# Adding each expert block to the residual on chip, inside the block loop, in place of a scatter table in HBM

## The chip, the cores and the metric

One core of a Trainium2 chip. The metric is the device time of one execution in microseconds (us), the median over the runs. Inputs, weights and outputs lie in HBM and are float32; every matmul is a float32 matmul, which the profile shows as two instructions on TensorE, each with a weight load of its own.

## The reference, cut to what matters

One layer of a hybrid decoder over 512 prompt tokens and 64 sample tokens (8 sequences of 8): modulation, a pooling group and a block-sparse attention group, an output projection, then a mixture of experts. The change touches the last part alone, and there the way in which the experts' rows come back to the tokens:

```python
def _routed_experts(x, expert, weight, w_gate, w_up, w_down):
    ...
    xr = x[row_tok].reshape(n_blocks, ROW_BLOCK, D)

    def expert_block(args):
        xb, e = args
        return (jax.nn.silu(xb @ w_gate[e]) * (xb @ w_up[e])) @ w_down[e]

    yr = lax.map(expert_block, (xr, blk_e)).reshape(n_blocks * ROW_BLOCK, D)
    contrib = yr[dest].astype(jnp.float32) * w_s[:, None]
    return jax.ops.segment_sum(contrib, tok_s, num_segments=N)
...
    x = x + gt2 * _hier_moe(h2, w_group, b_group, w_expert, b_expert, w_gate, w_up, w_down)
```

Every one of the 576 tokens goes to two of 32 experts (D = 1024, 512 hidden columns), and the two results are added with weights, scaled by the gate gt2 of the modulation and added to the residual x.

## The kernel before, in words

The kernel has one program per engine, tied by semaphores. Attention and projections fill the first 540 us. Then tokens are routed, the normed tokens are stored row by row in the table h2d in HBM, and the expert stage begins. Routed rows are cut into blocks of 64 rows of one expert; there are at least 32 blocks, two per turn of a loop (p is 0 or 1), and 32 in the run shown.

A block holds two halves of a token's 1024 columns in the two halves of the 128 partitions: partitions 0 to 63 carry columns 0 to 511 of its 64 rows, partitions 64 to 127 columns 512 to 1023. Per block:

- SyncE (load_expert, L342) loads w_gate, w_up and w_down of the next but one block, 2 MB each, into one of two sets of buffers, each as soon as TensorE is done with what lay there (semaphores gate_done, gate_up, down).
- POOL (pool_expert, L475) gathers rows of h2d for a later block (L455) and scatters the block's result Yo to the table y2 in HBM (L491), to rows by token and choice.
- TensorE (pe_expert, L1554) runs gate and then up (L1563: 8 k-steps, two 64-column halves side by side, 256 columns), turns the next block's rows (turn_rows, L1550), turns the product of silu(gate) and up (L1573), and runs down (L1584: 512 columns).
- ScalarE (L801 to L809) takes the silu of gate's bank after up is done (L804), copies the turned product to SBUF (L806) and the turned rows (L809).
- VectorE (dve_expert, L1154) multiplies silu and up (L1156) and copies down's bank to Yo (L1160), in bank 4 or 5 by turns.

Ahead of the loop POOL clears a tile of zeros (L437), from which SyncE fills y2, 4 x 576 rows of 512 floats (L360); POOL clears the two gather buffers (L462, L463). The weights of choices stand both per token (wts) and per block row (wtab). The last block of all is not scattered: VectorE builds a one-hot tile spread_last (L1166: a row's token, times the row's weight), and TensorE multiplies Yo with it, which gives the block's part of all 576 tokens at once, features in partitions (L1598 for the prompt, four pairs of 64 rows by 128 columns over 512 columns; L1603 for the 64 sample tokens). VectorE adds these to the residual xP and xS, scaled by gt2 (L1190; L1181 and L1184). After the last scatter y2 is read back (L380), ScalarE weighs the first choice (L816), VectorE adds the second (L1175), TensorE turns the sums in 40 transposes (L1616), VectorE adds them to the residual (L1206), and SyncE writes the output as the parts get ready (L385, L387).

The order on every engine is the program's own, written out by hand; the semaphores final (adds to the residual), c_turned (joins done), y_out and spread_ready (Yo and the one-hot written) carry the change's order.

Of the kernel before, what the change touches and what calls it, by code (L numbers as in the profile page):

```python
# [47 lines left out]
def build_kernel(nc, d, o):  # L48
# [4 lines left out]
    with ctx:  # L53
# [3 lines left out]
        def sem(name):  # L57
# [68 lines left out]
        y2 = nc.dram_tensor("y2", (4 * NT, 512), f32, kind="Internal").ap()  # L126
# [12 lines left out]
            "listed_rows", "weights_listed", "weights_summed", "last_spread", "list_staged", "list_cleared", "x_turned", "xT_ready", "gate_done", "gate_up", "count_ready", "silu_ready", "act_ready", "a_turned",  # L139
            "aT_ready", "down", "y_out", "weighted", "combined", "c_turned", "final", "stored",  # L140
# [4 lines left out]
        y_back = [sem(f"y_back{i}") for i in range(TT)]  # L145
        y_scat = [sem(f"y_scattered{i}") for i in range(2)]
# [70 lines left out]
        first = rms2[0:1, :]  # L217
# [16 lines left out]
        six = [topi[:, 2 + i:3 + i] for i in range(2)]  # L234

        spread_last = big[:, 5120:5120 + NT]
        count2 = big[:, 5120 + NT:5120 + 2 * NT]
        join_bank = [[B[6], B[7]], [B[4], B[5]], [B[2], B[3]], [B[6], B[7]], [B[4], B[5]]]
        NJ = 10
        wtab = big[:, 5120 + 2 * NT:5120 + 2 * NT + MAXBLK]  # L240
        last_two = topf[:, 0:2]
        zeros = uxr[:, 0:512]
        yb = [[ring[:, (2 * i + j) * 1024:(2 * i + j + 1) * 1024] for j in range(2)] for i in range(TT)]
        yc = [ring[:, (2 * TT + i) * 1024:(2 * TT + 1 + i) * 1024] for i in range(2)]
# [19 lines left out]
        def _(sp):  # L264
# [83 lines left out]
            for i, w in enumerate((wg, wu, wd)):  # L348
# [24 lines left out]
            sp.wait_ge(y_scat[0], 16 * n_pair + 16)  # L373
            sp.wait_ge(y_scat[1], 16 * n_pair)
            sp.sem_inc(s["settle"], 1)
            for t in range(TT):
                r = min(128, NT - 128 * t)
                for k in range(2):
                    a = 2 * (k * NT + 128 * t)
                    sp.dma_start(yb[t][k][0:r, :], y2[a:a + 2 * r, :].rearrange("(p h) n -> p (h n)", h=2))\  # L380
                        .then_inc(y_back[t], 16)
            yT = o["yT"].rearrange("(k p) t -> p k t", p=128)
            for t in range(TT - 1):
                sp.wait_ge(s["final"], NJ + KT * (t + 1))
                sp.dma_start(yT[:, :, 128 * t:128 * t + 128], xP[:, :, 128 * t:128 * t + 128]).then_inc(s["stored"], 16)  # L385
            sp.wait_ge(s["final"], NJ + KT * (TT - 1) + 2)
            sp.dma_start(yT[:, :, NP:NT], xS[:, :, :]).then_inc(s["stored"], 16)  # L387
# [8 lines left out]
        def _(pool):  # L396
# [40 lines left out]
            pool.memset(zeros, 0.0).then_inc(s["zeroed"], 1)  # L437
            pool.wait_ge(s["zeroed"], 5)
# [5 lines left out]
            pool.tensor_scalar(spread_last[:, 0:64], C["iota"], 2.0, C["half"], ALU.mult, ALU.add).then_inc(s["placed"], 1)  # L444
            pool.wait_ge(s["placed"], 5)
            for j in range(NT // 64):
                pool.tensor_scalar(count2[:, 64 * j:64 * j + 64], spread_last[:, 0:64], 128.0 * j + 2, None, ALU.add)\
                    .then_inc(s["placed"], 1)

            pool.wait_ge(s["count_ready"], 1)  # L450
            n_last = pool.value_load(nint[0:1, 3 + NOV:4 + NOV], min_val=NE // 2 - 1, max_val=MAXBLK // 2 - 1)
# [11 lines left out]
            pool.memset(Xg[1], 0.0).then_inc(s["list_cleared"], 1)  # L463
            pool.wait_ge(s["listed_rows"], 1)
            pool.wait_ge(s["list_cleared"], 2)
# [6 lines left out]
            for p in range(2):  # L472

                pool.dma_start(first[:, 2 * p:2 * p + 2], d["consts"][p:p + 1, 0:2]).then_inc(y_scat[p], 16)
            def pool_expert(i, p, last):  # L475
                q = 1 - p
                pool.wait_ge(gathered[q], 16 * i + 16 * (p + 1))
                stage(gix[q][:, :], tblS[:, 0, ds(2 * i + (p + 3), 1)], 4 * i + (2 * p + 4))
# [3 lines left out]
                if last:  # L482
                    return
# [11 lines left out]
            pool.wait_ge(s["filled"], 32)  # L495
            with pool.Fori(0, n_last) as i:
                for p in range(2):
                    pool_expert(i, p, False)

            pool.tensor_copy(last_two[:, 0:1], tblS[:, 0, ds(2 * n_last + 1, 1)]).then_inc(s["last_spread"], 1)  # L500
            pool.tensor_copy(last_two[:, 1:2], wtab[:, ds(2 * n_last + 1, 1)]).then_inc(s["last_spread"], 1)
            pool_expert(n_last, 0, False)
            pool_expert(n_last, 1, True)


# [78 lines left out]
        def _(act):  # L584
# [226 lines left out]
            for t in range(TT):  # L811
                r = min(128, NT - 128 * t)
                act.wait_ge(y_back[t], 32)
                if t >= 2:
                    act.wait_ge(s["c_turned"], NJ + 2 * t - 2)
                act.activation(yc[t % 2][0:r, :], yb[t][0][0:r, :], ACT.Copy, scale=wts[0:r, 0, t:t + 1])\  # L816
                    .then_inc(s["weighted"], 1)


        @block.vector  # L820
        def _(dve):
# [315 lines left out]
            then(dve.tensor_copy(tblS[:, 1, 0:MAXBLK], scat))  # L1137
# [14 lines left out]
            then(dve.tensor_copy(wtab, B[3][:, 0:MAXBLK]))  # L1152
            n_last = dve.value_load(nint[0:1, 3 + NOV:4 + NOV], min_val=NE // 2 - 1, max_val=MAXBLK // 2 - 1)
# [7 lines left out]
            with dve.Fori(0, n_last) as i:  # L1161
                for p in range(2):
                    dve_expert(i, p)
            dve.wait_ge(s["last_spread"], 2)
            dve.wait_ge(s["placed"], 14)
            dve.tensor_scalar(spread_last, count2, last_two[:, 0:1], last_two[:, 1:2], ALU.is_equal, ALU.mult)\  # L1166
                .then_inc(s["last_spread"], 1)
            for p in range(2):
                dve_expert(n_last, p)

            def combine(t):
                r = min(128, NT - 128 * t)
                dve.wait_ge(y_back[t], 32)
                dve.wait_ge(s["weighted"], t + 1)
                dve.scalar_tensor_tensor(yc[t % 2][0:r, :], yb[t][1][0:r, :], wts[0:r, 1, t:t + 1], yc[t % 2][0:r, :],  # L1175
                                         ALU.mult, ALU.add).then_inc(s["combined"], 1)
            def join_sample(f, bank, need):
                add = part[:, 0:4 * NS].rearrange("p (k b q) -> p k b q", k=4, b=NB)
                if need is not None:
                    dve.wait_ge(s["final"], need)  # L1180
                then(dve.tensor_tensor(  # L1181
                    add, bank.rearrange("p k (b q) -> p k b q", b=NB),
                    modT[:, 5 * KT + 4 * f:5 * KT + 4 * f + 4, 1:NSEQ].unsqueeze(3).to_broadcast([128, 4, NB, NQ]), ALU.mult))
                dve.tensor_tensor(xS[:, 4 * f:4 * f + 4, :], xS[:, 4 * f:4 * f + 4, :],  # L1184
# [523 lines left out]
```

## Time and profile before

| | |
|---|---|
| median of 3 runs | 1106.88 us (1105.16 to 1109.57) |
| the profiled execution, whole | 1105.24 us |
| its span, first to last instruction | 1103.3 us |
| mean granted TensorE clock | 0.956 |
| TensorE busy | 895.2 us (81%) |
| VectorE busy | 325.6 us (30%) |
| ScalarE busy | 318.6 us (29%) |
| POOL busy | 118.0 us (11%) |
| DMA | 413.08 MB, mean 374 GB/s |

PE is TensorE's matmuls, PEld its weight loads, DVE VectorE, ACT ScalarE, SP SyncE. Times count from the span's start. The ends of matmuls are modelled, so differences between starts are safer than durations. In a line of the timeline the bracket has the idle time before the group and what ended it.

### The profile page before, as it was taken

The numbers are of one execution on the slowest core, as the hardware profiler recorded it, in microseconds if no ns is written. First come the engines' busy times: TensorE is split into PE (matmuls) and PEld (weight loads), VectorE is DVE, ScalarE is ACT, GpSimd is POOL, SyncE is SP. The second block draws the span as 40 slices with busy tenths as digits, with TensorE's granted clock in tenths as the row PEclk, the third lists the DMA queues.
The fourth block names the chain that finished last, engine by engine and source line by source line (L and its number), as shares of the span: only waits on it lengthen the run. The fifth ranks groups of instructions, "written<-read, shape, count | busy, mean of one in ns | idle before, by whom it ended". The sixth has DMA issues, their size and how long they took to land. (4 is left out here: it accounts for less than half of the span.)

```text
span 1103.3 us, 19436 instructions
## 1 busy us (share of the span) xinstructions
PE 895.2 (81%) x7120; PEld 457.0 (41%) x7120; DVE 325.6 (30%) x732; ACT 318.6 (29%) x983; POOL 118.0 (11%) x184
## 2 busy tenths in 40 slices
PE   5679999998977888889857997777787777777774
PEld 2224535353434435343534554344344434443443
DVE  0442232263666584525472100000000000000008
ACT  3222615362546456343631111111111011111111
POOL 0000112000000000000322211111111111111110
PEclk9889999998989999989986999999999999999996
DMA  9999999999699986799895999999999999999976
GB/s 371 417 404 391 354 395 401 394 370 383 208 391 393 345 302 221 248 389 339 329 405 210 427 425 425 426 426 428 424 428 428 425 427 426 428 425 426 425 301 193
DMA packets 110149, 413.08 MB, mean 374 GB/s; under 512 B 16539, under 2 KB 21276, under 8 KB 94850
## 3 DMA queue, kind: packets, MB, share of 16 engines
q1 hardware_dynamic: 101026, 391.15, 89.8%
q10 hardware_dynamic: 3712, 11.82, 2.8%
q0 software_dynamic: 5344, 9.26, 2.2%
q8 instruction: 38, 0.62, 0.2%
q14 instruction: 29, 0.24, 0.1%
HBM read 400.02 MB, written 20.20 MB: 381 GB/s over the span
## 5 line engine op out<-in xcount | busy, mean ns | idle before, releaser
L1563 PE MATMUL bank<-ring,big 128*64 128x256 f32 x2048 | 235.7, 384 | 72.7 <-DMA ring<-in_w_up 42.3
L1563 PEld LDWEIGHTS bank<-ring,big 128*64 128x64 f32 x2048 | 149.0, 138 | 171.6 <-DMA ring<-in_w_up 54.1
L1584 PE MATMUL bank<-ring,big 128*64 128x512 f32 x512 | 116.9, 598 | 15.2 <-ACT big L806 15.2
L804 ACT ACTIVATE big<-bank 128x256 f32<-128x256 f32 x32 | 12.3, 385 | 387.4 <-PE bank L1563 387.4
L1156 DVE TENSOR_TENSOR big<-big,bank 128x256 f32<-128x256 f32 x32 | 13.5, 421 | 297.8 <-ACT big L804 297.8
L625 ACT ACTIVATE big<-bank 128x256 f32<-128x256 f32 x128 | 47.9, 380 | 149.2 <-DVE big L889 142.1
L1301 PE MATMUL bank<-ring,part 128*32 128x512 f32 x512 | 71.2, 643 | 10.5 <-ACT big L625 10.5
L889 DVE TENSOR_TENSOR big<-bank,cst 128x512 f32<-128x512 f32 x64 | 44.0, 688 | 99.1 <-PE bank L1301 98.7
L1309 PE MATMUL bank<-ring,big 128*16 128x128 f32 x2048 | 71.2, 282 | 0.3
L643 ACT ACTIVATE big<-big,ebias 128x256 f32<-128x256 f32 x128 | 63.4, 499 | 15.9 <-DVE ebias L914 15.9
L1160 DVE COPY big<-bank 128x512 f32<-128x512 f32 x32 | 22.1, 692 | 150.9 <-PE bank L1584 150.9
L1584 PEld LDWEIGHTS bank<-ring,big 128*64 128x64 f32 x512 | 34.2, 136 | 77.3 <-issue 54.6
L455 POOL DMA_INDIRECT big<-h2d,topi x35 | 36.9, 1053 | 263.1 <-PE bank L1550 260.6
L1329 PE MATMUL bank<-cst,big 128*128 128x128 f32 x256 | 42.7, 295 | 21.1 <-ACT big L643 20.9
L1309 PEld LDWEIGHTS bank<-ring,big 128*16 128x16 f32 x2048 | 51.8, 99 | 13.2 <-issue 11.3
L1395 PE MATMUL bank<-hP,wbuf 128*128 128x512 f32 x128 | 57.0, 598 | 0.0
L1329 PEld LDWEIGHTS bank<-cst,big 128*128 128x128 f32 x256 | 29.9, 149 | 40.4 <-ACT big L643 29.6
L491 POOL DMA_INDIRECT y<-big,topi x31 | 31.8, 1025 | 138.8 <-DVE big L1160 138.8
L892 DVE TENSOR_REDUCE bmax<-big 128x2 f32<-128x512 f32 x64 | 43.9, 686 | 2.2
L441 POOL TENSOR_SCALAR hP<-hP,modT 128x512 f32<-128x512 f32 x8 | 12.4, 1565 | 229.3 <-DVE hP L1007 229.3
L1395 PEld LDWEIGHTS bank<-hP,wbuf 128*128 128x128 f32 x128 | 23.7, 190 | 31.8 <-issue 30.1
L633 ACT ACTIVATE big<-bank 128x256 f32<-128x256 f32 x64 | 24.1, 376 | 29.9 <-PE bank L1329 29.7
(304 smaller groups left out, 994.5 us busy)
## 6 DMA issues: line engine op xcount, KB each, us to landing
ring<-in_kT SPq DMA_DIRECT2D x256, 256.0 KB, 7.5
ring<-in_v SPq DMA_DIRECT2D x256, 256.0 KB, 7.6
ring<-in_w_gate SPq DMA_DIRECT2D x32, 2048.0 KB, 27.4
ring<-in_w_up SPq DMA_DIRECT2D x32, 2048.0 KB, 27.6
ring<-in_w_down SPq DMA_DIRECT2D x32, 2048.0 KB, 27.3
ring<-in_w_ada SPq DMA_DIRECT2D x12, 2048.0 KB, 14.0
ring<-in_w_in SPq DMA_DIRECT2D x4, 2048.0 KB, 25.7
wbuf<-in_w_in SPq DMA_DIRECT2D x3, 2048.0 KB, 9.9
```

The costliest lines, as they stand in the source:

```text
L455: pool.indirect_dma_start(Xg[p], None, h2d, bass.IndirectOffsetOnAxis(gix[p][:, :], 0), bounds_check=2 * NT - 1, oob_is_err=False).then_in ...
L491: pool.indirect_dma_start(y2, bass.IndirectOffsetOnAxis(six[p][:, :], 0), Yo[p], None, bounds_check=4 * NT - 1, oob_is_err=False)\
L625: ins = act.activation(unused[2 * (c % 4) + n], B[c % 2][:, BLK * n:BLK * (n + 1)], ACT.Copy, accum_out=gsum[:, 2 * c + n:2 * c + n + 1])
L643: act.activation(L[:, BLK * n:BLK * (n + 1)], L[:, BLK * n:BLK * (n + 1)], ACT.Exp, bias=ebias[:, n:n + 1], accum_out=esum[:, n:n + 1]).th ...
L889: dve.tensor_tensor(L[:, CH * c:CH * (c + 1)].rearrange("p (n k) -> p n k", n=2), sc, jb, ALU.add)\
L892: ins = dve.tensor_reduce(bmax[:, 2 * c:2 * c + 2], L[:, CH * c:CH * (c + 1)].rearrange("p (n k) -> p n k", n=2), AX.X, ALU.max)
L1301: last = pe.matmul(B[c % 2][32 * j:32 * j + 32, :], qst[:, j, :], kslot[c][:, :, j, :], start=True, stop=True)
L1309: last = pe.matmul(B[4][32 * j:32 * j + 16, 0:128], PT[:, t, 16 * j:16 * j + 16], rhs, start=t == 0, stop=t == 32)
L1329: last = pe.transpose(B[g % 2][:, 128 * t:128 * t + 128], L[:, a:a + 128], C["ident"])
L1395: last = pe.matmul(zbank[m][:, :], zw[:, k, 128 * m:128 * m + 128], hP[:, k, :], start=k == 0, stop=k == KT - 1)
L1563: last = pe.matmul(B[1 + w][64 * f:64 * f + 64, 0:256], xv[:, c, h, :], wv[:, k, 256 * f:256 * f + 256], start=k == 0, stop=k == KT - 1)
L1584: last = pe.matmul(B[4 + p][64 * h:64 * h + 64, :], av[:, c, f, :], wv[:, k, 512 * h:512 * h + 512], start=k == 0, stop=k == FF // 128 - 1)
```

## The change

Every block, and not the last alone, is added to the residual by the one-hot matmul. The table y2, its clearing, the scatters, the read-back, the weighing and the 40 transposes go. The block's Yo and one-hot (spread_, two of each) are used in the next block: TensorE runs its four joins after each half of gate, after the first half of up, and after the transposes of the product, each into banks 6 and 7, and the sample tokens' matmuls after the second and the fourth join, into bank 5. VectorE adds the eight chunks of 512 tokens to xP one by one, and the sample part to xS, and writes the one-hot of the block from the row names and weights that POOL copies for it. Join c waits until VectorE has added join c-1. The silu starts after gate alone. In the first block a cleared Yo and a cleared one-hot are joined; after the loop the last block is joined as before, and the output is written in four parts of 512 KB by feature, with the sample part in between.

```diff
@@ tiles
-        y2 = nc.dram_tensor("y2", (4 * NT, 512), f32, kind="Internal").ap()
...
-        spread_last = big[:, 5120:5120 + NT]
...
+        spread_ = [big[:, 5120:5120 + NT], hP[:, 4:6, :].rearrange("p k t -> p (k t)")[:, 0:NT]]
+        join_bank = [[B[6], B[7]], [B[4], B[5]], [B[2], B[3]], [B[6], B[7]], [B[0], B[1]]]
+        JT, JF = 10, 9
...
+        named_ = [topf[:, 2 * i:2 * i + 2] for i in range(2)]
@@ SyncE
-            sp.wait_ge(s["zeroed"], 5)
-            sp.dma_start(y2.rearrange("(p j) n -> p j n", p=128), zeros.unsqueeze(1).to_broadcast([128, 4 * NT // 128, 512]))\
-                .then_inc(s["filled"], 16)
...
-                    sp.dma_start(yb[t][k][0:r, :], y2[a:a + 2 * r, :].rearrange("(p h) n -> p (h n)", h=2))\
-                        .then_inc(y_back[t], 16)
...
+            for c in range(4):
+                sp.wait_ge(s["final"], 2 * JF * n_pair + (2 + (2, 4, 8, 10)[c]))
+                sp.sem_inc(s["settle"], 1)
+                sp.dma_start(yT[c][:, :, 0:NP], xO[:, c]).then_inc(s["stored"], 16)
+                if c == 1:
...
+                    sp.dma_start(o["yT"].rearrange("(k p) t -> p k t", p=128)[:, :, NP:NT], xS[:, :, :]).then_inc(s["stored"], 16)
@@ POOL
+            pool.memset(Yo[1], 0.0).then_inc(s["list_cleared"], 1)
...
                 gather(q)
...
-                pool.wait_ge(y_scat[p], 16 * i + 16)
-                stage(six[p][:, :], tblS[:, 1, ds(2 * i + p, 1)], 4 * i + (2 * p + 5))
-                pool.wait_ge(s["y_out"], 2 * i + p + 3)
-
-                pool.wait_ge(y_scat[1 - p], 16 * i + 16 * (p + 1))
+
+                pool.wait_ge(s["spread_ready"], 2 * i + p + 1)
                 pool.sem_inc(s["settle"], 1)
-                pool.indirect_dma_start(y2, bass.IndirectOffsetOnAxis(six[p][:, :], 0), Yo[p], None,
-                                        bounds_check=4 * NT - 1, oob_is_err=False)\
-                    .then_inc(y_scat[p], 16)
...
+                pool.tensor_copy(named_[p][:, 0:1], tblS[:, 0, ds(2 * i + p, 1)]).then_inc(s["block_named"], 1)
+                pool.tensor_copy(named_[p][:, 1:2], wtab[:, ds(2 * i + p, 1)]).then_inc(s["block_named"], 1)
@@ ScalarE
-                    act.wait_ge(s["gate_up"], 2 * i + p + 1)
+                    act.wait_ge(s["gate_done"], 2 * i + p + 1)
                     act.activation(gs[p], B[1][:, 0:256], ACT.Silu).then_inc(s["silu_ready"], 1)
@@ VectorE
+            def join_chunk(bank, h, c):
+                k = 4 * h + c
+                return dve.scalar_tensor_tensor(xP[:, k, :], bank[:, :], modT[:, 5 * KT + k, 0:1], xP[:, k, :], ALU.mult, ALU.add)
...
             def dve_expert(i, p):
-                dve.wait_ge(s["silu_ready"], 2 * i + p + 1)
-                dve.tensor_tensor(aa[p], gs[p], B[2][:, 0:256], ALU.mult).then_inc(s["act_ready"], 1)
+                dve.wait_ge(s["final"], 2 * JF * i + (JF * p + 2))
+                for c in range(4):
+                    if c == 3:
+                        dve.wait_ge(s["silu_ready"], 2 * i + p + 1)
+                        dve.wait_ge(s["gate_up"], 2 * i + p + 1)
+                        dve.tensor_tensor(aa[p], gs[p], B[2][:, 0:256], ALU.mult).then_inc(s["act_ready"], 1)
+                    for h in range(2):
+                        dve.wait_ge(s["c_turned"], 2 * JT * i + (JT * p + 2 * c + h + 1 + (c >= 2)))
+                        join_chunk(B[6 + h], h, c).then_inc(s["final"], 1)
+                dve.wait_ge(s["c_turned"], 2 * JT * i + (JT * p + JT))
+                dve.tensor_tensor(sample_add, B[5][:, :].rearrange("p (k b q) -> p k b q", k=KT, b=NB), sample_gate, ALU.mult)\
+                    .then_inc(s["sample_part"], 1)
...
+                dve.tensor_tensor(xS[:, :, :], xS[:, :, :], part[:, 0:KT * NS].rearrange("p (k t) -> p k t", k=KT), ALU.add)\
+                    .then_inc(s["final"], 1)
+                dve.wait_ge(s["block_named"], 4 * i + (2 * p + 2))
+                dve.tensor_scalar(spread_[p], count2, named_[p][:, 0:1], named_[p][:, 1:2], ALU.is_equal, ALU.mult)\
+                    .then_inc(s["spread_ready"], 1)
                 dve.wait_ge(s["down"], 2 * i + p + 1)
-
-                dve.wait_ge(y_scat[p], 16 * i + 16)
-                dve.tensor_copy(Yo[p], B[4 + p][:, :]).then_inc(s["y_out"], 1)
...
+                dve.tensor_copy(Yo[p], B[4][:, :]).then_inc(s["y_out"], 1)
...
@@ TensorE
+            def join_pair(banks, q, c):
+                for h in range(2):
+                    pe.matmul(banks[h][:, :], Yo[q][64 * h:64 * h + 64, 128 * c:128 * c + 128],
+                              spread_[q][64 * h:64 * h + 64, 0:NP], start=True, stop=True).then_inc(s["c_turned"], 1)
+
+            def join_samples(bank, q, h, at):
+                for c in range(4):
+                    last = pe.matmul(bank[:, at + NS * c:at + NS * c + NS], Yo[q][64 * h:64 * h + 64, 128 * c:128 * c + 128],
+                                     spread_[q][64 * h:64 * h + 64, NP:NT], start=True, stop=True)
+                last.then_inc(s["c_turned"], 1)
...
                         for f in range(2):
                             last = pe.matmul(B[1 + w][64 * f:64 * f + 64, 0:256], xv[:, c, h, :],
                                              wv[:, k, 256 * f:256 * f + 256], start=k == 0, stop=k == KT - 1)
...
+                        if k % 4 == 3 and (w, k) != (1, KT - 1):
+
+                            c = 2 * w + k // 4
+                            if c == 0:
+                                pe.wait_ge(s["y_out"], 2 * i + p + 2)
+                                pe.wait_ge(s["spread_ready"], 2 * i + p + 2)
+                            pe.wait_ge(s["final"], 2 * JF * i + (JF * p + 2 * c + 2))
+                            join_pair(B[6:8], 1 - p, c)
+                            if c == 1:
+                                join_samples(B[5], 1 - p, 0, 0)
...
                 last.then_inc(s["a_turned"], 1)
+
+                pe.wait_ge(s["final"], 2 * JF * i + (JF * p + 8))
+                join_pair(B[6:8], 1 - p, 3)
+                pe.wait_ge(s["c_turned"], 2 * JT * i + (JT * p + 5))
+                join_samples(B[5], 1 - p, 1, 4 * NS)
+
                 pe.wait_ge(s["aT_ready"], 2 * i + p + 1)
...
-                        last = pe.matmul(B[4 + p][64 * h:64 * h + 64, :], av[:, c, f, :], wv[:, k, 512 * h:512 * h + 512],
+                        last = pe.matmul(B[4][64 * h:64 * h + 64, :], av[:, c, f, :], wv[:, k, 512 * h:512 * h + 512],
...
```

## Rows read from the trace of the kernel before

**Rows 1.** The page, its first line.

```profile
span 1103.3 us, 19436 instructions
```

**Rows 2.** Chain of waits in order of time: start us, us, what.

```profile
656.31 6.93 PE bank L1563 x64
663.26 26.15 DMA ring<-in_w_up
689.46 3.70 PE bank L1563 x32
...
1035.75 3.70 PE bank L1563 x32
```

**Rows 3.** Stretch: length, busy (x) PE, PEld, DVE, ACT, POOL, clock, DMA, GB/s.

```profile
663.00:1040.00 377.00, 289.35 (x2071) 152.30 (x2068) 26.82 (x49) 45.95 (x85) 59.06 (x96) 1.00 1.01 426
```

**Rows 4.** Timeline of TensorE over one early block: start, us, engine, line, what.

```profile
640.25 3.65 PE L1584 MATMUL bank<-ring,big 128*64 128x512 f32 x16 [0.47 <-ACT big L806]
643.73 7.08 PE L1563 MATMUL bank<-ring,big 128*64 128x256 f32 x64
650.74 0.66 PE L1550 MATMUL bank<-cst,big 128*128 128x128 f32 x4
651.75 0.44 PE L1573 MATMUL bank<-cst,big 128*128 128x128 f32 x2 [0.35 <-DVE big L1156]
652.66 3.65 PE L1584 MATMUL bank<-ring,big 128*64 128x512 f32 x16 [0.47 <-ACT big L806]
```

**Rows 5.** Timeline of ScalarE and VectorE in another early block.

```profile
613.62 0.38 ACT L804 ACTIVATE big<-bank 128x256 f32<-128x256 f32 x1 [10.17 <-PE bank L1563]
614.03 0.42 DVE L1156 TENSOR_TENSOR big<-big,bank 128x256 f32<-128x256 f32 x1 [6.53 <-ACT big L804]
```

**Rows 6.** Timeline of the last block's join: weight loads, chunk adds, last sample add.

```profile
1075.59 0.30 PEld L1598 LDWEIGHTS bank<-big 64*128 64x128 f32 x4 [1.68 <-DVE big L1160]
...
1076.13 0.19 PEld L1598 LDWEIGHTS bank<-big 64*128 64x128 f32 x2 [0.23 <-issue]
1076.56 0.19 PEld L1598 LDWEIGHTS bank<-big 64*128 64x128 f32 x2 [0.24 <-issue]
1076.75 5.36 DVE L1190 SCALAR_TENSOR_TENSOR wbuf<-bank,modT,wbuf 128x512 f32<-128x512 f32 x8 [1.22 <-PE bank L1598]
...
1079.53 0.97 PEld L1603 LDWEIGHTS bank<-big 64*128 64x128 f32 x16 [1.02 <-DVE wbuf L1190]
...
1083.46 0.42 DVE L1184 TENSOR_TENSOR uxr<-uxr,part 128x256 f32<-128x256 f32 x1
```

**Rows 7.** Timeline of TensorE in the attention stage, three array shapes in turn.

```profile
420.04 0.39 PE L1429 MATMUL bank<-ring,vP 128*64 128x128 f32 x4
420.36 0.49 PE L1444 MATMUL bank<-kP,qP 64*128 64x128 f32 x4
420.78 0.66 PE L1329 MATMUL bank<-cst,big 128*128 128x128 f32 x4
```

**Rows 8.** The page's DMA queues: packets, MB, share of 16 engines.

```profile
q0 software_dynamic: 5344, 9.26, 2.2%
```

**Rows 9.** Timeline: VectorE writes the one-hot tile.

```profile
1047.91 0.58 DVE L1166 TENSOR_SCALAR big<-big,topf 128x576 f32<-128x576 f32 x1 [2.25 <-POOL topf L501]
```

**Rows 10.** Start of the expert stage: timeline, then a stretch as in Rows 3.

```profile
584.80 0.52 POOL L463 MEMSET big<- 128x512 f32 x1
591.85 9.31 PE L1563 MATMUL bank<-ring,big 128*64 128x256 f32 x64 [0.77 <-ACT big L800]
606.50 7.08 PE L1563 MATMUL bank<-ring,big 128*64 128x256 f32 x64
...
591.80:607.00 15.20, 14.33 (x92) 7.72 (x94) 0.61 (x2) 2.47 (x4) 3.62 (x6) 0.85 0.56 215
```

**Rows 11.** The last down (timeline), and the landing of the output's L385 issues.

```profile
1071.14 3.65 PE L1584 MATMUL bank<-ring,big 128*64 128x512 f32 x16 [0.47 <-ACT big L806]
...
DMA to landing us min/median/max: 3.2/3.2/4.3
```

More of the change, by code:

```diff
@@ L371, in _ @@
                     load_expert(e, p, 2 * i + (NE + p - 4))
[L373 to L379, printed above, removed]
-                    sp.dma_start(yb[t][k][0:r, :], y2[a:a + 2 * r, :].rearrange("(p h) n -> p (h n)", h=2))\
-                        .then_inc(y_back[t], 16)
[L382 to L387, printed above, removed]
+            yT = o["yT"].rearrange("(h c p) t -> c p h t", h=2, c=4)
+            xO = wbuf[:, :].rearrange("p (h c t) -> p c h t", h=2, c=4)
+            for c in range(4):
[3 more added lines that the diff above has]
+                if c == 1:
+                    sp.wait_ge(s["final"], 2 * JF * n_pair + 8)
+                    sp.sem_inc(s["settle"], 1)
+                    sp.dma_start(o["yT"].rearrange("(k p) t -> p k t", p=128)[:, :, NP:NT], xS[:, :, :]).then_inc(s["stored"], 16)
             for p in range(2):
@@ L443, in _ @@
             pool.wait_ge(s["mixS"], 1)
[L444 removed]
+            pool.tensor_scalar(spread_[0][:, 0:64], C["iota"], 2.0, C["half"], ALU.mult, ALU.add).then_inc(s["placed"], 1)
             pool.wait_ge(s["placed"], 5)
             for j in range(NT // 64):
[L447 removed]
+                pool.tensor_scalar(count2[:, 64 * j:64 * j + 64], spread_[0][:, 0:64], 128.0 * j + 2, None, ALU.add)\
                     .then_inc(s["placed"], 1)
             pool.wait_ge(s["count_ready"], 1)
[L451 removed]
+            n_pair = pool.value_load(nint[0:1, 0:1], min_val=NE // 2, max_val=MAXBLK // 2)
             pool.wait_ge(s["h2_stored"], 16 * TT)
@@ L471, in _, with pool_expert @@
                 gather(n % 2)
-            for p in range(2):
-                pool.dma_start(first[:, 2 * p:2 * p + 2], d["consts"][p:p + 1, 0:2]).then_inc(y_scat[p], 16)
-            def pool_expert(i, p, last):
+            def pool_expert(i, p):
                 q = 1 - p
                 pool.wait_ge(gathered[q], 16 * i + 16 * (p + 1))
-                stage(gix[q][:, :], tblS[:, 0, ds(2 * i + (p + 3), 1)], 4 * i + (2 * p + 4))
+                stage(gix[q][:, :], tblS[:, 0, ds(2 * i + (p + 3), 1)], 2 * i + (p + 4))
                 pool.wait_ge(s["x_turned"], 2 * i + p + 2)
@@ L1166, in _ @@
[L1166 to L1184, printed above, removed]
-                                  part[:, 0:4 * NS].rearrange("p (k t) -> p k t", k=4), ALU.add).then_inc(s["final"], 1)
+            dve.wait_ge(s["final"], 2 * JF * n_pair + 2)
@@ L1186, in _ @@
             for c in range(4):
                 for h in range(2):
-                    k = 4 * h + c
-                    dve.wait_ge(s["c_turned"], 2 * c + h + 1)
-                    dve.scalar_tensor_tensor(xP[:, k, :], join_bank[c][h][:, :], modT[:, 5 * KT + k, 0:1], xP[:, k, :],
-                                             ALU.mult, ALU.add).then_inc(s["final"], 1)
-            for f in range(2):
-                dve.wait_ge(s["c_turned"], NJ - 1 + f)
-                join_sample(f, join_bank[4][f][:, 0:4 * NS].rearrange("p (k t) -> p k t", k=4), NJ - 1 if f else None)
@@ L1195, in _ @@
[L1195 to L1211 removed]
+                    dve.wait_ge(s["c_turned"], 2 * JT * n_pair + (2 * c + h + 1 + 2 * (c >= 2)))
@@ new lines, in _ @@
+                    join_chunk(join_bank[c][h], h, c).then_inc(s["final"], 1)
+                if c == 1:
+                    for h in range(2):
+                        dve.wait_ge(s["c_turned"], 2 * JT * n_pair + (5 + h))
+                        then(dve.tensor_tensor(sample_add[:, 4 * h:4 * h + 4], join_bank[4][h][:, 0:4 * NS].rearrange(
+                            "p (k b q) -> p k b q", k=4, b=NB), sample_gate[:, 4 * h:4 * h + 4], ALU.mult))
+                        dve.tensor_tensor(xS[:, 4 * h:4 * h + 4, :], xS[:, 4 * h:4 * h + 4, :],
+                                          part[:, 4 * h * NS:4 * (h + 1) * NS].rearrange("p (k t) -> p k t", k=4), ALU.add)\
+                            .then_inc(s["final"], 1)
@@ L1553, in _ @@
             turn_rows(0)
+            pe.wait_ge(s["list_cleared"], 3)
+            def join_pair(banks, q, c):
+                for h in range(2):
+                    pe.matmul(banks[h][:, :], Yo[q][64 * h:64 * h + 64, 128 * c:128 * c + 128],
[5 more added lines that the diff above has]
+                last.then_inc(s["c_turned"], 1)
             def pe_expert(i, p):
@@ L1589, in _ @@
                     pe_expert(i, p)
-            for p in range(2):
-                pe_expert(n_last, p)
-            pe.wait_ge(s["last_spread"], 3)
-            pe.wait_ge(s["y_out"], 2 * n_last + 4)
+            pe.wait_ge(s["y_out"], 2 * n_pair + 2)
+            pe.wait_ge(s["spread_ready"], 2 * n_pair + 2)
+            pe.wait_ge(s["final"], 2 * JF * n_pair + 2)
+            pe.wait_ge(s["xT_ready"], 2 * n_pair + 1)
             for c in range(4):
                 if c == 3:
-                    pe.wait_ge(s["final"], 2)
-                for h in range(2):
-                    pe.matmul(join_bank[c][h][:, :], Yo[1][64 * h:64 * h + 64, 128 * c:128 * c + 128],
-                              spread_last[64 * h:64 * h + 64, 0:NP], start=True, stop=True).then_inc(s["c_turned"], 1)
@@ L1600, in _ @@
-            pe.wait_ge(s["final"], 4)
-            for c in range(4):
-                for h in range(2):
-                    last = pe.matmul(join_bank[4][h][:, NS * c:NS * c + NS], Yo[1][64 * h:64 * h + 64, 128 * c:128 * c + 128],
-                                     spread_last[64 * h:64 * h + 64, NP:NT], start=True, stop=True)
-                    if c == 3:
-                        last.then_inc(s["c_turned"], 1)
-            for t in range(TT):
-                r = min(128, NT - 128 * t)
-                pe.wait_ge(s["combined"], t + 1)
-                if t == 1:
-                    pe.wait_ge(s["final"], 6)
-                if t >= 2:
-                    pe.wait_ge(s["final"], NJ + KT * (t - 1))
-                for k in range(KT):
-                    last = pe.transpose(B[2 * (t % 2) + k // 4][:, 128 * (k % 4):128 * (k % 4) + r],
-                                        yc[t % 2][0:r, 128 * k:128 * k + 128], C["ident"][0:r, 0:r])
-                    if k % 4 == 3:
-                        last.then_inc(s["c_turned"], 1)
+                    pe.wait_ge(s["final"], 2 * JF * n_pair + 4)
@@ L1622, in constants @@
+                join_pair(join_bank[c], 1, c)
+                if c == 1:
+                    for h in range(2):
+                        join_samples(join_bank[4][h], 1, h, 0)
 def constants():
```

82 lines of the change are left out of this document (23 added, 59 removed).

## The prediction

> **What bounds the kernel now.** I read the page's span first [rows 1], then the chain of waits, because it says which work ended last in each stage. Up to 656.31 us that chain runs through TensorE from block to block: the 64 gate and up instructions, then down, then gate again. From 663.26 us it is another picture: a wait of 26.15 us for a load of w_up, 3.70 us of matmuls, and again, thirteen such waits in all [rows 2]. From 689.46 to 1035.75 us lie eleven of these steps of two blocks, so a block takes 31.48 / 2 = 15.74 us. The table by stretches agrees: from 663 to 1040 us the DMA engines are busy all the time at 426 GB/s, and TensorE's granted clock is 1.00, its 2.4 GHz level, with 289.35 of 377 us busy [rows 3]. So the expert stage is bound by the DMA engines today, and TensorE has about 88 us to spare in those 24 blocks, 3.7 us per block. The whole question is whether the work that the change gives to TensorE fits into these 3.7 us.
>
> **How fast TensorE could go.** The first blocks answer that, since their weights lie ready. From one down (640.25) to the next (652.66) is 12.41 us [rows 4]. In that block gate and up take 7.01 us up to the first turn of the next rows, and down takes 3.48 us up to the next gate. The rest, 1.92 us, is a chain through other engines: the silu starts with the turn and takes 0.38 us, the multiply with up 0.42 us [rows 5]; from the turn's start (650.74) to the transposes of the product (651.75) are 1.01 us, and from those to down (652.66) 0.91 us [rows 4].
>
> **What the change takes out of a block.** The silu waits for gate alone and runs beside up, so the multiply starts where the silu did: 0.41 us less (613.62 to 614.03 in [rows 5]). The copy of the turned product (it ends the 0.91 us) runs beside the last join; of the 0.91 us only the two transposes stay, about 0.27 us (two of the four that the block's first turn does in some 0.5 us). That leaves 12.41 - 0.41 - 0.91 + 0.27 = 11.36 us.
>
> **What it puts in.** Per block TensorE gets four joins (a pair of 512-column matmuls each, 64 rows by 128 columns) and two groups of four 64-column matmuls for the sample tokens. The kernel before does exactly these once, at its end, so they have rows. A matmul shows as two instructions, with one weight load each. Weight loads of the join start at 1075.59, 1076.13 and 1076.56 us: one pass of a pair takes 0.43 us, and the first pass 0.54 us, because its weights are not loaded ahead, 0.11 us more [rows 6]. A join streams for 2 x 0.43 = 0.86 us. The samples took 16 loads in 0.97 us, two row halves side by side, so 8 steps of some 0.11 us (0.97 less the last pair's 0.19, over seven steps) [rows 6]. In the new order one half's eight loads come in a row, with no other half beside them: 8 x 0.11 = 0.89 us for each group. If the two halves shared one loader the step would be half as long, 0.45 us; I take 0.89, because two loads of the two halves are busy 0.19 us together there [rows 6] and so run side by side, not in turn; 0.45 stays for the low end.
>
> **The price of changing the array's shape.** Gate, up and down use 128 rows by 64 columns, the joins 64 by 128, the transposes 128 by 128. In the attention stage such changes follow each other with nothing to wait for: four instructions of 128*64 from 420.04, four of 64*128 from 420.36, four of 128*128 from 420.78 [rows 7]. Four such instructions of 128 columns are two passes side by side, 0.22 us (512 columns take 0.43 us a pass). The first step took 0.32 us, so 0.10 us were lost; the second took 0.42 us, of which 0.11 is the unhidden load and 0.09 the loss. I take 0.09 us. The Trainium skill has a rule for this that speaks against the change: "TensorEngine Tiling (Array Packing)", section Key Properties, says that changing the tiling mode, and not just the tile, drains TensorE. By that rule, the trace agrees, with the 0.09 to 0.10 us. Without this loss the sum would be 23 us shorter (eight changes x 0.09 us x 32 blocks), about 1160 us. So a join costs: change in 0.09, first load 0.11, stream 0.86, change back 0.09, first load of 64 columns 0.05 (half of 128): 1.20 us. Four joins are 4.80 us, two sample groups 1.78 us, and a block takes 11.36 + 4.80 + 1.78 = **17.9 us** on TensorE. That is 2.2 us more than the DMA engines take now.
>
> **Who covers whom then.** The loads: 3 x 2.1 MB of weights and half of the software queue's 9.26 MB (gathers and scatters move the same rows) over 32 blocks, 0.15 MB [rows 8], are 6.44 MB, at 426 GB/s 15.1 us, under 17.9: the waits for w_up go away. VectorE gets eight chunk adds (5.36 us for eight), the sample adds (1.8 us from 1082.11 to 1083.88) [rows 6], a one-hot of 576 columns (0.58 us [rows 9]), and keeps its multiply (0.42 us [rows 5]) and the copy of down (under 0.8 us, from down's end at 1074.79 to the join at 1075.59 [rows 6, 11]): some 9 of 17.9 us. Banks 6 and 7 are single, so join c waits for the adds of join c-1: adds begin 1.16 us after the join's first load and take 1.34 us for the two, 2.5 us in all; from one join to the next TensorE itself needs 1.06 us for the join and 1.87 us for half of gate (a quarter of 7.01 us, with a change and a first load), so the wait ends in time, by 0.4 us where it is tightest (the second join). Behind it on TensorE stand the rest of gate and all of up, so a miss there is paid in full. POOL loses a scatter per block and gets two small copies, which stand behind its next gather's issue and are due only after the last join; behind VectorE's wait for them stand the one-hot and the copy of down, on which the next block's first join waits, 1.8 us after that block's start. ScalarE gets nothing, SyncE's queue loses the clearing's issue. None of these sets the end.
>
> **Start and end.** POOL clears one more tile of 512 columns ahead of the first gather: 0.52 us [rows 10], paid in full. Gate of block 0 starts at 591.85 us and of block 1 at 606.50 us, 14.65 us, 2.24 more than later blocks: its 64 gate and up instructions last 9.31 us against 7.08 [rows 4], in a stretch whose granted clock is 0.85 on average, part of it at the lower level of 1.2 GHz [rows 10]. I leave that excess as it is. The clearing of y2 and its scatters cost DMA time that no longer bounds; I cost their removal at nothing in the middle. After the last block the scatter's wait, read-back, combine and 40 transposes go. Down of the last block starts at 1071.14 us and lasts 3.48 us as above, to 1074.62; the copy, the join and the adds end at 1083.88 us [rows 6, 11] and stay as they are. Then one output of 512 KB: 3.2 to 4.3 us to land [rows 11]. That makes 9.26 us and 3.2 to 4.3, 12.5 to 13.6; I take 13.0 us, where today it is 1103.3 - 1074.6 = 28.7 us: 15.7 us won.
>
> **The sum.** 591.85 + 0.52 = 592.4; block 0 takes 14.65 + 5.5 = 20.15 us; 31 blocks of 17.9 are 554.9; the tail is 13.0: a span of 1180.4 us against 1103.3 [rows 1], 77.1 us more. The profiled execution took 1105.24 us, so 1182.3; the median of the runs shown, 1106.88, stands 1.6 us above that execution, so I predict **1184 us**, 7% slower. Break-even is a block of 17.9 - 77.1 / 32 = 15.5 us.
>
> **Rivals.** First, on the other side: the joins fit beside the loads and the DMA engines stay the bound. It decides below 15.1 us of TensorE per block. Then some 4.6 MB of scatters and 4.7 MB of clearing (4 x 576 rows of 512 floats, by the code) go from the bound, 22 us at 426 GB/s, with 15.7 us of the tail: 1107 - 37.7 = 1069 us. For it: VectorE and the banks have room. Against: the mere columns, with the cheap samples, make 11.36 + 3.43 + 0.89 = 15.7 us. 4%. Second, the change of shape costs nothing and the samples are cheap: 15.7 us per block, 2.2 x 32 = 70 us less than forecast, 1114 us. Against it stand the losses in [rows 7]; 5%. Third, the single banks bind: if VectorE's handshakes make three joins of a block wait 0.5 us each, the block takes 19.4 us and the run 1232 us; the margin of 0.4 us at the second join is thin, but the adds' row was taken with VectorE in the same loop of waits; 6%. That leaves 85% for the forecast.
>
> **The range.** Down: samples at 0.45 us give 17.0 us per block and 1155; a little less drain on top, 1150. Up: 0.7 us per block for waits and register work in TensorE's queue, 1206. It leaves out the rivals, 15% together. A difference under about 0.5% could not be told from none here. The forecast and the third rival are slower, the first is faster; of the second's 5%, at +0.6%, I put 2 on slower, 2 on within and 1 on faster. Slower 0.93, within 0.02, faster 0.05.
>
> **What would show it.** In the changed profile: gate to gate 17.9 us without a wait for in_w_up in the chain; the chain through TensorE; DMA share near 0.85; eight chunk adds per block within some 6 us; weight loads of the samples at 0.11 us; about 13 us from the last down to the end. The forecast is wrong if in_w_up still ends the waits, if TensorE waits for VectorE's adds to wbuf, or if the join's first loads follow a gate pass without the 0.1 us.

## The result, and the profile after

The changed kernel takes 1183.74 us (median of 4 runs, 1182.12 to 1185.23) against 1106.7 us (4 runs of the kernel before): a ratio of 1.0693, 95% interval 1.0675 to 1.0711. The forecast was 1184 us. The profiled execution took 1182.58 us over a span of 1180.7 us; the sum had 1180.4.

From the page: the span, busy time by engine, the software queue, and the shares of the chain that ended last, by line. In the new kernel's numbering L1525 is gate and up, L1507 the joins, L1512 the sample matmuls, L1561 down, L1499 and L1544 the transposes, L1117 VectorE's chunk adds.

```profile
span 1180.7 us, 22196 instructions
...
PE 1077.6 (91%) x8104; PEld 547.5 (46%) x8104; DVE 546.3 (46%) x1042; ACT 312.7 (26%) x978; POOL 85.3 (7%) x182
...
q0 software_dynamic: 2800, 4.73, 1.1%
...
PE bank L1525 20%; PE bank L1507 12%; PE bank L1561 10%; PE bank L1512 5%; PE bank L1499 2%; PE bank L1544 1%; DVE wbuf L1117 0%; DMA big<-h2d,topi 0%; DVE part L1154 0%; DVE big L1141 0%; DVEq L53 0%; ACT big L767 0%; POOL big L446 0%; POOL topi L442 0%; DVEq L1149 0%
```

The loads of w_up, a third of the chain before [rows 2], are gone from it; TensorE holds all of the expert stage but its edges. The software queue moves half of its bytes [rows 8]. The table by stretches says the same of the middle (columns as in [rows 3], which it answers to): TensorE is busy 436.84 of 437 us at its upper clock, and the loads come to 360 GB/s, not 426.

```profile
663.00:1100.00 437.00, 436.84 (x2884) 226.87 (x2883) 208.96 (x319) 46.95 (x86) 35.75 (x100) 1.00 0.95 360
```

One block on TensorE, from the timeline (start us, us, engine, line, what), to be held against [rows 4]:

```profile
810.55 1.90 PE L1525 MATMUL bank<-ring,big 128*64 128x256 f32 x16
812.38 1.13 PE L1507 MATMUL bank<-hP,big 64*128 64x512 f32 x4
813.44 1.95 PE L1525 MATMUL bank<-ring,big 128*64 128x256 f32 x16
815.32 1.13 PE L1507 MATMUL bank<-hP,big 64*128 64x512 f32 x4
816.28 1.00 PE L1512 MATMUL bank<-hP,big 64*128 64x64 f32 x8
817.21 1.95 PE L1525 MATMUL bank<-ring,big 128*64 128x256 f32 x16
819.08 1.13 PE L1507 MATMUL bank<-hP,big 64*128 64x512 f32 x4
820.14 1.95 PE L1525 MATMUL bank<-ring,big 128*64 128x256 f32 x16
822.02 0.66 PE L1499 MATMUL bank<-cst,big 128*128 128x128 f32 x4
822.68 0.44 PE L1544 MATMUL bank<-cst,big 128*128 128x128 f32 x2
823.05 1.13 PE L1507 MATMUL bank<-hP,big 64*128 64x512 f32 x4
824.02 1.00 PE L1512 MATMUL bank<-hP,big 64*128 64x64 f32 x8
824.95 3.65 PE L1561 MATMUL bank<-ring,big 128*64 128x512 f32 x16
...
828.43 1.90 PE L1525 MATMUL bank<-ring,big 128*64 128x256 f32 x16
```

Gate to gate is 17.88 us, and no line has a bracket with idle time, so TensorE never waited. Read the starts: a join lasts 1.06 us to the next quarter's start, a quarter of gate and up with the change to the next join 1.88 us, a sample group 0.93 us, from the turn of the next rows to the transposes of the product 0.66 us where it was 1.01.

VectorE in the same block, at the first two joins:

```profile
813.54 1.41 DVE L1117 SCALAR_TENSOR_TENSOR wbuf<-bank,modT,wbuf 128x512 f32<-128x512 f32 x2 [2.08 <-PE bank L1507]
816.48 1.41 DVE L1117 SCALAR_TENSOR_TENSOR wbuf<-bank,modT,wbuf 128x512 f32<-128x512 f32 x2 [1.52 <-PE bank L1507]
```

The brackets say that it waits for TensorE, 2.08 and 1.52 us; the adds of the first join end at 814.95 us, 0.37 us before the second join starts.

The stage's two ends: gate of block 0, the start of block 1, the last down.

```profile
593.53 3.68 PE L1525 MATMUL bank<-ring,big 128*64 128x256 f32 x16 [0.77 <-ACT big L767]
...
613.88 1.90 PE L1525 MATMUL bank<-ring,big 128*64 128x256 f32 x16
...
1164.65 3.65 PE L1561 MATMUL bank<-ring,big 128*64 128x512 f32 x16
```

From the last down's end, taken as its start and the 3.48 us from a down to the next gate (1164.65 + 3.48), to the end of the span are 12.6 us, where they were 28.7.

### The profile page after: what moved, and what is told of

Read it like the earlier page. It is cut to its first block and busy times, and to the rows that moved or that the text cites. A ratio compares the mean times of both kernels' runs of the same rounds, so it can differ in the third digit from the quotient of the medians.

```text
span 1180.7 us, 22196 instructions
## 1 busy us (share of the span) xinstructions
PE 1077.6 (91%) x8104; PEld 547.5 (46%) x8104; DVE 546.3 (46%) x1042; ACT 312.7 (26%) x978; POOL 85.3 (7%) x182
## 3 DMA queue, kind: packets, MB, share of 16 engines
q0 software_dynamic: 2800, 4.73, 1.1%
## 5 line engine op out<-in xcount | busy, mean ns | idle before, releaser
L1117 DVE SCALAR_TENSOR_TENSOR wbuf<-bank,modT,wbuf 128x512 f32<-128x512 f32 x264 | 185.8, 746 | 249.4 <-PE bank L1507 249.4
L1525 PE MATMUL bank<-ring,big 128*64 128x256 f32 x2048 | 249.4, 386 | 0.8 <-ACT big L767 0.8
L1525 PEld LDWEIGHTS bank<-ring,big 128*64 128x64 f32 x2048 | 139.1, 137 | 126.1 <-issue 69.0
L1561 PE MATMUL bank<-ring,big 128*64 128x512 f32 x512 | 116.9, 598 | 0.0
L592 ACT ACTIVATE big<-bank 128x256 f32<-128x256 f32 x128 | 47.9, 379 | 149.6 <-DVE big L847 142.5
L771 ACT ACTIVATE big<-bank 128x256 f32<-128x256 f32 x32 | 12.3, 384 | 274.4 <-PE bank L1525 274.4
L1507 PE MATMUL bank<-hP,big 64*128 64x512 f32 x272 | 77.3, 645 | 1.0 <-DVE big L1141 1.0
L773 ACT ACTIVATE big<-bank 128x256 f32<-128x256 f32 x32 | 12.3, 384 | 234.9 <-PE bank L1544 234.9
L1507 PE MATMUL bank<-big 64*128 64x512 f32 x256 | 72.3, 641 | 0.0
L1561 PEld LDWEIGHTS bank<-ring,big 128*64 128x64 f32 x512 | 33.9, 136 | 57.0 <-issue 54.8
L1512 PEld LDWEIGHTS bank<-hP,big 64*128 64x128 f32 x272 | 34.9, 188 | 15.9 <-issue 15.9
L1512 PEld LDWEIGHTS bank<-big 64*128 64x128 f32 x256 | 33.4, 188 | 15.4 <-issue 15.4
```

What stands on the lines that cost most here:

```text
L592: ins = act.activation(unused[2 * (c % 4) + n], B[c % 2][:, BLK * n:BLK * (n + 1)], ACT.Copy, accum_out=gsum[:, 2 * c + n:2 * c + n + 1])
L1117: return dve.scalar_tensor_tensor(xP[:, k, :], bank[:, :], modT[:, 5 * KT + k, 0:1], xP[:, k, :], ALU.mult, ALU.add)
L1507: pe.matmul(banks[h][:, :], Yo[q][64 * h:64 * h + 64, 128 * c:128 * c + 128], spread_[q][64 * h:64 * h + 64, 0:NP], start=True, stop=True) ...
L1512: last = pe.matmul(bank[:, at + NS * c:at + NS * c + NS], Yo[q][64 * h:64 * h + 64, 128 * c:128 * c + 128], spread_[q][64 * h:64 * h + 64, ...
L1525: last = pe.matmul(B[1 + w][64 * f:64 * f + 64, 0:256], xv[:, c, h, :], wv[:, k, 256 * f:256 * f + 256], start=k == 0, stop=k == KT - 1)
L1561: last = pe.matmul(B[4][64 * h:64 * h + 64, :], av[:, c, f, :], wv[:, k, 512 * h:512 * h + 512], start=k == 0, stop=k == FF // 128 - 1)
```

## The experiments

Each edit is to the changed kernel, but for the run on the scatters. A time without an interval is that of one execution, and the argument then rests on the length of a block in its trace.

**Sample matmuls side by side.** The two halves alternate after the fourth join, each into its own bank; nothing is left after the second join.

```diff
-                            if c == 1:
-                                join_samples(B[5], 1 - p, 0, 0)
...
-                    last = pe.transpose(B[3][:, 128 * c:128 * c + 128], aa[p][:, 128 * c:128 * c + 128], C["ident"])
+                    last = pe.transpose(B[4][:, 128 * c:128 * c + 128], aa[p][:, 128 * c:128 * c + 128], C["ident"])
...
-                join_samples(B[5], 1 - p, 1, 4 * NS)
+                for c in range(4):
+                    for h in range(2):
+                        last = pe.matmul((B[5], B[3])[h][:, 256 * h + NS * c:256 * h + NS * c + NS],
...
```

> The sample tokens' matmuls of the two halves alternate, each half into a bank of its own (the turned product moves to bank 4 to free bank 3). My theory: a weight load of 128 columns takes 0.11 us and is what each sample step costs, and two halves load side by side, so 8 steps a block remain of 16: 17.88 - 0.89 = 17.0 us from gate to gate and about 1155 us. Rival: the steps are paced by something that the two halves share (one loader, or the issue of instructions): 17.9 us and 1184 us as before.

Measured: 1153.55 us. Its TensorE timeline, the first join of two blocks and the samples between them:

```profile
799.94 1.13 PE L1508 MATMUL bank<-hP,big 64*128 64x512 f32 x4
...
810.74 1.00 PE L1550 MATMUL bank<-hP,big 64*128 64x64 f32 x16
...
816.99 1.13 PE L1508 MATMUL bank<-big 64*128 64x512 f32 x4
```

A block takes 17.05 us. All sixteen instructions now last the 1.00 us that eight lasted, so the two halves do run side by side: the theory, and not the rival (one loader, or the issue of instructions), and with it not the shared loader that was the low end of the forecast's range. That the step is the length of a load follows from its agreement with the 0.11 us of an unhidden load [rows 6]; it was not tried by itself.

**Without the third join.**

```diff
-                        if k % 4 == 3 and (w, k) != (1, KT - 1):
+                        if k % 4 == 3 and w == 0:
...
-                for c in range(4):
+                for c in (0, 1, 3):
```

> The third join of every block (between the halves of up) and its two adds are left out, so 256 of the 1024 columns get the last block alone. My theory: with it go 0.86 us of streaming and 0.34 us for two changes of the array's shape and two first loads: 17.88 - 1.20 = 16.7 us a block, about 1145 us. Rival (changing the shape costs nothing): 0.86 us a block, 17.0 us and 1156 us. Second rival (VectorE's adds set the pace through the single banks): more than 1.20 us a block, below 1140 us.

Measured: 1142.43 us. Its TensorE timeline, up in one piece, and the turn of one block and of the next:

```profile
804.56 0.66 PE L1499 MATMUL bank<-cst,big 128*128 128x128 f32 x4
...
817.63 3.67 PE L1525 MATMUL bank<-ring,big 128*64 128x256 f32 x32
821.23 0.66 PE L1499 MATMUL bank<-cst,big 128*128 128x128 f32 x4
```

Turn to turn is 16.67 us, 1.21 us less than with the join. So a join costs 1.2 us where it streams 0.86: the price of the two changes of shape with their unhidden loads is there, and the rival without it is out (17.0 us a block). By the Trainium skill's rule ("TensorEngine Tiling (Array Packing)", Key Properties) each change is a drain; the run shows the sum of drains and first loads, not each by itself. VectorE lost two adds as well, and no more than 1.2 us went: it does not set the pace.

**Without any join in the loop.** All of L1507 and L1512 and their adds are left out of the loop; only the last block is joined.

```diff
-                            join_pair(B[6:8], 1 - p, c)
...
-                join_pair(B[6:8], 1 - p, 3)
...
-                        join_chunk(B[6 + h], h, c).then_inc(s["final"], 1)
```

> No block but the last is joined: joins, sample matmuls and their adds are left out of the loop, so the residual gets the last block alone; gathers, loads, copies and one-hots stay. My theory: the DMA engines are the bound again, without scatters and clearing: 6.44 MB a block at 426 GB/s, 15.1 us, waits for in_w_up back in the chain, about 1069 us; so the joins cost some 115 us and the table's traffic was worth some 22. Rival: the scatters and the clearing cost the loads nothing, so blocks stay at 15.7 us and only the end is won: about 1091 us.

Measured: 1075.55 us. From its chain of waits (start us, us, what) and its table by stretches:

```profile
688.46 3.70 PE bank L1513 x32
692.17 26.96 DMA ring<-in_w_up
...
1052.36 3.67 PE bank L1513 x32
...
1057.62 3.67 PE bank L1534 x16
...
663.00:1000.00 337.00, 267.66 (x1907) 140.83 (x1908) 37.81 (x67) 43.92 (x80) 33.37 (x92) 1.00 1.01 426
```

The loads bind again, at 426 GB/s, and a block takes (1052.36 - 688.46) / 24 = 15.16 us, where the theory had 15.1. Putting the joins into the loop costs 1183.7 - 1075.6 = 108 us. But the time lies between the theory and its rival, over 6 us above the 1069 us that the forecast's first rival had too, so the table's traffic was worth less than that. That asked for the next run.

**The kernel before without its scatters.**

```diff
-            sp.wait_ge(y_scat[0], 16 * n_pair + 16)
-            sp.wait_ge(y_scat[1], 16 * n_pair)
+            sp.wait_ge(s["filled"], 32)
+            sp.wait_ge(s["y_out"], 2 * n_pair + 1)
...
-                pool.indirect_dma_start(y2, bass.IndirectOffsetOnAxis(six[p][:, :], 0), Yo[p], None,
-                                        bounds_check=4 * NT - 1, oob_is_err=False)\
-                    .then_inc(y_scat[p], 16)
...
```

> The kernel before without its scatters: the clearing, the read-back and the rest stay, so the output gets the last block and zeros for the others. It asks what the table's traffic was worth, since the kernel without joins came out at 1076 and not at 1069 us. My theory now: the scatters cost the loads more than their bytes (15.74 us a block with them, 15.16 without, where 0.15 MB at 426 GB/s are 0.35 us), and the clearing cost nothing, since it lay ahead of blocks whose weights were there already: 15.2 us a block, some 14 us in all, about 1093 us. Rival (each by its bytes: 0.35 us a block, and the clearing 11 us): 15.4 us a block and about 1097 us.

Measured: 1093.74 us against 1104.87, ratio 0.9888, interval 0.9840 to 0.9936, which is 1087 to 1098 us: the time alone does not part the two. Its chain does (and below it, from its page and from the page of the kernel before, what HBM was read and written):

```profile
687.92 3.70 PE bank L1556 x32
...
1052.36 3.70 PE bank L1556 x32
...
1057.89 3.68 PE bank L1577 x16
...
HBM read 400.02 MB, written 12.07 MB: 378 GB/s over the span
...
HBM read 400.02 MB, written 20.20 MB: 381 GB/s over the span
```

A block takes (1052.36 - 687.92) / 24 = 364.44 / 24 = 15.19 us: a scatter cost the loads 15.74 - 15.19 = 0.55 us, not 0.35. Whether that is more than it moves stays open. The 0.35 us count the bytes of the software queue, 9.26 MB with the scatters and 4.73 without, 0.15 MB for each of the 31 scatters. What HBM was written falls by 8.13 MB, 0.26 MB a scatter, and these would take 0.62 us at 426 GB/s.

The last down starts at 1057.89 us with the clearing, at 1057.62 without it (the run without joins), so the clearing delayed no block. In the kernel before its transfer is issued at 554.4 us and lands 31.7 us later, ahead of block 0's gate at 591.85 us [rows 10]; the loop's loads, which wait for that gate, come after it.

**Two bfloat16 parts.** If TensorE's work for the joins is the bound, halving what they stream should be worth much. The result is weighted on its way to SBUF and kept as a high and a low part; the one-hot holds ones.

```diff
-                dve.tensor_copy(Yo[p], B[4][:, :]).then_inc(s["y_out"], 1)
+                dve.tensor_scalar(Yp[p][0], B[4][:, :], named_[p][:, 1:2], None, ALU.mult).then_inc(s["y_high"], 1)
+                dve.wait_ge(s["y_high"], 2 * i + p + 1)
+                dve.scalar_tensor_tensor(Yp[p][1], B[4][:, :], named_[p][:, 1:2], Yp[p][0], ALU.mult, ALU.subtract).then_inc(s["y_out"], 1)
...
+                        last = pe.matmul(banks[h][:, :], Yp[q][j][64 * h:64 * h + 64, 128 * c:128 * c + 128],
+                                         spread16[q][64 * h:64 * h + 64, 0:NP], start=j == 0, stop=j == 1)
```

> The block's result is weighted and split into two bfloat16 parts, high and low, the one-hot holds ones, and joins and samples are two bfloat16 passes in place of a float32 matmul's two; VectorE makes one more pass of 512 columns per block. My theory (TensorE's order is the bound, and a join is paid by its streaming): a bfloat16 pass of 512 columns takes half of 0.43 us, so a join 0.77 instead of 1.20 us: 17.88 - 1.72 = 16.2 us a block, about 1129 us, if the samples' loads stay at 0.11 us; if these get shorter too, down to 15.3 us and 1100 us. Rival (VectorE or the banks' hand-over bind): 17.9 us or more, since VectorE gets 0.7 us more work.

Measured: 1079.71 us, beside 1107.97 for the kernel before on the same chip. TensorE's timeline, the stretch, and from the chain of waits a load and the matmuls that it released:

```profile
801.93 0.61 PE L1512 MATMUL bank<-hP,big 64*128 64x512 bf16 x4
802.47 1.95 PE L1533 MATMUL bank<-ring,big 128*64 128x256 f32 x16
804.35 0.61 PE L1512 MATMUL bank<-hP,big 64*128 64x512 bf16 x4
804.79 0.39 PE L1520 MATMUL bank<-hP,big 64*128 64x64 bf16 x8
805.12 1.95 PE L1533 MATMUL bank<-ring,big 128*64 128x256 f32 x16
...
816.58 0.61 PE L1512 MATMUL bank<-big 64*128 64x512 bf16 x4
...
663.00:1000.00 337.00, 336.85 (x2715) 165.57 (x2716) 213.46 (x322) 42.98 (x80) 33.23 (x92) 1.00 1.01 426
...
999.99 25.73 DMA ring<-in_w_up
1025.77 1.95 PE bank L1533 x16
```

A block takes 14.65 us, less than either estimate. A join goes from 1.06 to 0.54 us (four of them 2.08 us) and a sample group from 0.93 to 0.33 us (two, 1.20 us), 3.28 us together for the 3.23 that the block lost. The theory had the direction and the bound; it had both prices too high. VectorE has more work than in the changed kernel, and the block is shorter: it was not the bound. In this stretch TensorE is busy all the time and the loads run at 426 GB/s. The two are close, but not level: the loads alone need 15.16 us a block (the run without joins), so at 14.65 us TensorE uses up the lead that they have from the early blocks. Its only wait for a load that the profile lists comes late, at 1025.77 us, and is 0.46 us long. With many more blocks the loads would bind again, near 15.2 us; that is an estimate from these rows and was not run. The same kernel in more executions:

> The same kernel as in the look before (bfloat16 high and low parts), now timed. A block took 14.65 us there with the DMA engines at 426 GB/s all through, so TensorE and the loads are level. My theory: 1080 us, some 2.5% under the kernel before and 4 us above the kernel without joins. Rival: the look was a lucky one, and the level pair of bounds costs more in other executions: above 1085 us.

Measured: 1079.63 us against 1106.15, ratio 0.9766, interval 0.9745 to 0.9787. This version is faster than both kernels, and the rival (above 1085 us) is out.

**Sample tokens summed over the blocks.**

```diff
+            def sum_samples(q, start=False, stop=False):
+                for j in range(2):
+                    for h in range(2):
+                        last = pe.matmul((B[5], B[3])[h][:, :], spread16[q][64 * h:64 * h + 64, NT - 128:NT],
+                                         Yp[q][j][64 * h:64 * h + 64, :], start=start and j == 0, stop=stop and j == 1)
...
-                                join_samples(B[5], 1 - p, 0, 0)
+                                sum_samples(1 - p)
```

> On top of the bfloat16 parts, the sample tokens are summed over all blocks in two banks (one-hot as the weights, the result's 512 columns streamed, one pair of passes more after the second join), turned once at the end and added once; VectorE's sample work leaves the loop, 1.4 us a block. My theory: TensorE gives 2 x 0.24 us of short steps for 0.43 us, so nothing changes where the loads bind: 1077 to 1081 us. Rival (VectorE's 11 of 14.65 us hold TensorE up somewhere): more than 0.3 us a block in the early blocks that TensorE bounds, and the whole down to the 1075 us without joins.

Measured: 1080.91 us, ratio 0.9762, interval 0.9740 to 0.9784: no difference from the version before it. An early block of its timeline, from down to down:

```profile
621.68 3.65 PE L1568 MATMUL bank<-ring,big 128*64 128x512 f32 x16
...
627.05 0.61 PE L1510 MATMUL bank<-hP,big 64*128 64x512 bf16 x4
...
629.91 0.60 PE L1518 MATMUL bank<-big,hP 64*128 64x512 bf16 x4
630.44 1.95 PE L1535 MATMUL bank<-ring,big 128*64 128x256 f32 x16
...
636.31 3.65 PE L1568 MATMUL bank<-ring,big 128*64 128x512 f32 x16
```

The block takes 14.63 us, 0.02 less than without this edit. The pair of sums takes 0.53 us of TensorE; the two groups of 0.33 us that it replaces held one change of shape more, which the fourth join now ends with itself. VectorE's rest buys nothing. (The expectation's 11 us of VectorE work in a block were too many: 213.46 of 337 us in the stretch above are 9.3.)

## Why the prediction was right

**The bound moves to TensorE: right.** It follows from the spare time of 3.7 us per block against 6.6 us of joins and samples, less the 1.05 us that the change takes out; the run without joins shows both sides, 15.16 us a block by the loads and 17.88 us with the joins.

**What goes out of a block: right.** The turn-to-transposes stretch fell by 0.35 us (0.41 foretold), and the last join starts 0.37 us after the transposes (0.27 and a change of 0.09).

**What comes in: right.** Joins: 1.20 us each foretold, 1.21 measured by taking one out. Samples: 0.89 us foretold, 0.93 in the timeline, and 0.83 saved by laying the groups side by side. The block: 17.9 foretold, 17.88 measured.

**VectorE and the banks: right, and close.** The margin at the second join is 0.37 us (0.4 foretold; the 1.87 us for half of gate add up to 1.89 by its own terms, and 1.88 were measured). Two runs, one with less and one with more work on VectorE, moved the block by TensorE's share alone.

**Start and end.** Gate of block 0 starts at 593.53 us, 1.2 us later than foretold, and not for the reason that the sum had. It paid 0.52 us for the third clearing on POOL. But from VectorE's write of the routing table (L1136, now L1094) to that gate are 8.28 us in both kernels, 583.57 to 591.85 before and 585.25 to 593.53 now: POOL's clearings begin 0.7 us sooner after that write, and the third cost nothing. The write itself is 1.7 us later, which lies ahead of the expert stage; in the other runs that keep the change's start it comes between 581.07 and 585.51 us, so a single execution tells the start to a few us only. Block 0 took 20.35 us (20.15 foretold), the 31 others 554.3 (554.9), the end 12.6 (13.0). The errors, +1.2, +0.2, -0.6 and -0.4, cancel; that the span came out within 0.3 us is luck, and that the block came out at 17.88 is not.

**What was off.** The price of the third clearing, as above, and that of the first rival: it put the table's traffic at 22 us by bytes, and its time at 1069 us. The runs show 1076 us, and for the scatters 11 us between the medians and 13 between the last downs (1071.14 and 1057.89 us), for the clearing nothing. The sum did not use this term, since the removal was costed at nothing where TensorE binds. One of the signs was also badly chosen: the DMA share is 0.95, not 0.85, at 360 GB/s, so that share does not fall as the rate does.

## What to carry to other kernels

Before work is moved to an engine because it "has time", take the spare time of that engine per step of the loop, from the stretch where another bounds, and the price of the new work from rows of the same instructions; here 3.7 us against 6.6, less the 1.05 taken out, decided all. Small matmuls cost more than they stream (here 1.2 us for 0.86): count the weight loads that nothing hides and each change of the array's shape. And where the added passes are the bound, make the passes shorter first: a one-hot of ones is exact in bfloat16, and a value can be carried in a high and a low bfloat16 part, which loses only what the low part rounds away.

## What the runs showed of the hardware that was not expected

- A bfloat16 weight load of 64 rows by 128 columns lasted 95 ns on average, a float32 one 184 to 188 ns (weight loads of the joins and samples from 663 to 1000 us, bfloat16 run and changed kernel). The sample group of eight instructions, which streams few columns in either form, fell from 0.93 to 0.33 us, and a join of four passes from 1.06 to 0.54 us; the streams got shorter as well, so what the loads alone gave is not shown.
- A scatter of 0.15 MB by its queue, 0.26 MB by what HBM was written, cost the weight loads 0.55 us of a stage that the DMA engines bound.
- The DMA engines' busy share stayed at 0.95 when their rate fell from 426 to 360 GB/s; in the kernel before it was 1.01.
